# Ten partition sums by two rounded matmuls each, with decay levels issued in threes and some waits moved

## The diff under test

Ten of the sums over partitions take their squares as a rounded high part (a ScalarE copy) and a low part (a VectorE subtraction), and sum each by a rounded matmul with rounded ones. They are the norms before the first mixing layer, the memory attention and the second feed-forward layer, the first three heads of the recurrence, and the four heads of the differential attention. The levels of a head are issued at three places in threes, with four tiles in place of two. In each feed-forward layer the last block product of the seven-product part moves behind the third group of matmuls of the unit that follows; gate pair 2 takes other banks; three of four loads of a seven-product unit wait for an earlier event; and in several places VectorE's order of work changes.

```diff
+def gate_pair(j):
+    return 2 if j == 2 else j % 2
...
+SPLIT_NORMS = {S_MIX1: SQUARE_MIX1, S_ATT: SQUARE_ATT, S_FFN2: SQUARE_FFN2}
...
+        ones_r = at("ones_rounded", [P, P], F32R, arena + 100 * KB)
...
-        qk = [at(f"hgrn_qk{s}", ...) for s in range(2)]
+        qk = [at(f"hgrn_qk{s}", ...) for s in range(4)]
...
 # SyncE: loads of a seven-product unit
-                    if c < HEAD + 2:
-                        sp.wait_ge(w_lo_ready, gate_unit(base, c - 2) + 1)
-                    else:
-                        sp.wait_ge(w_lo_ready, seven_unit(base, c - 1, 0) + 1)
+                    sp.wait_ge(w_lo_ready, (gate_unit(base, c - 2) if c < HEAD + 2 else seven_unit(base, c - 2, 1)) + 1)
                     for slot, (src, odd) in ((1, (g, 0)), (3, (p_, 0)), (4, (p_, 1)), (0, (g, 1))):
+                        if slot == 0 and c >= HEAD + 2:
+                            sp.wait_ge(w_lo_ready, seven_unit(base, c - 1, 0) + 1)
...
 # TensorE
+            def sum_split(b, high, low_):
+                pe.matmul(bank[b][:, :], ones_r[:, :], high[:, :], start=True, stop=False)
+                return pe.matmul(bank[b][:, :], ones_r[:, :], low_[:, :], start=False, stop=True)
...
             def sum_over_partitions(g, b=7, w=0):
+                if g in SPLIT_NORMS:
+                    pe.wait_ge(square_lo, SPLIT_NORMS[g])
+                    sum_split(b, sumsq_hi, sumsq_lo).then_inc(sq_summed, 1)
+                    return
...
-                pe.wait_ge(w_lo_ready, seven_unit(base, TAIL, 0) + 1)
-                pe.wait_ge(p_copied, reads + READS)
-                product(4 if (TAIL - 1) % 2 == 0 else 0, 0, 0, A22, False).then_inc(unit_done, 1)
+                def last_product():
+                    pe.wait_ge(w_lo_ready, seven_unit(base, TAIL, 0) + 1)
+                    pe.wait_ge(p_copied, reads + READS)
+                    product(4 if (TAIL - 1) % 2 == 0 else 0, 0, 0, A22, False).then_inc(unit_done, 1)
+                return last_product
...
-                    if not first:
+                    if not first and j != 2:
                         pe.wait_ge(gu_scaled, 2 * (j + (h0 - 1)))
...
-                    hooks = {(0, 0, 1): lambda: sum_post(1), (1, 1, 2): sum_last}
+                    hooks = {(0, 0, 1): lambda: sum_post(1), (1, 1, 5): sum_last}
...
-                    gate_up(base + 1, 1, ..., {4 if f == 0 else 1: lambda: sum_over_partitions(sums)})
+                    gate_up(base + 1, 1, ..., {4: lambda: sum_over_partitions(sums)})
...
-                seven_products(f, base)
-                gate_halves(gate_unit(base, TAIL), TAIL, True, turn_first if tokens else None)
+                between = {(0, 2): seven_products(f, base)}
+                if tokens:
+                    between[1, 2] = turn_first
+                gate_halves(gate_unit(base, TAIL), TAIL, True, between)
...
-                hgrn_level(h, 0)
+                hgrn_levels(h, (0, 1, 2))
+
+            def hgrn_levels(h, levels):
+                for l in levels:
+                    hgrn_level(h, l)
...
             def hgrn_sum(h):
+                if h < HEADS - 1:
+                    pe.wait_ge(square_lo, SQUARE_O + h)
+                    sum_split(6, osq_hi, osq_lo).then_inc(o_summed, 1)
+                    return
...
                     if v == 5 + 2 * h:
-                        hooks[5] = then(hgrn_first, h)
-                        hooks[6] = then(hgrn_level, h, 1)
-                        hooks[7] = then(hgrn_level, h, 2)
+                        hooks[7] = then(hgrn_first, h)
                     if v == 6 + 2 * h:
-                        for l, part in ((3, 0), (4, 1), (5, 6), (6, 7)):
-                            hooks[part] = then(hgrn_level, h, l)
+                        hooks[6] = then(hgrn_levels, h, (3, 4, 5))
                     if v == 7 + 2 * h:
-                        hooks[0] = then(hgrn_level, h, 7)
-                        hooks[1] = then(hgrn_level, h, 8)
+                        hooks[1] = then(hgrn_levels, h, (6, 7, 8))
                     if v == 8 + 2 * h:
-                        hooks[3] = then(hgrn_sum, h)
+                        hooks[5 if h < HEADS - 1 else 3] = then(hgrn_sum, h)
...
             def map_sum(h):
-                pe.wait_ge(yb_sq, h + 1)
+                pe.wait_ge(square_lo, SQUARE_Y + h)
                 n = 8 + h
                 pe.wait_ge(map_pt, 3 * n + 3)
-                pe.matmul(bank[7][:, :], ones[:, :], ysq[:, :], start=True, stop=True).then_inc(yb_summed, 1)
+                sum_split(7, ysq_hi, ysq_lo).then_inc(yb_summed, 1)
...
-                    scores = hooks.get(2)
-                    hooks[2] = ... map_sum(h)
+                    scores = hooks.get(3)
+                    hooks[3] = ... map_sum(h)
...
 # ScalarE: the high parts, for example
+                if g in SPLIT_NORMS:
+                    act.wait_ge(sq_added, add_count(g, C - 1))
+                    act.copy(sumsq_hi[:, :], sumsq[:, :]).then_inc(square_hi, 1)
...
+                        if h < HEADS - 1:
+                            act.wait_ge(o_copied, 2 * h + 2)
+                            act.copy(osq_hi[:, :], osq[:, :]).then_inc(square_hi, 1)
...
-                    if g >= 2:
-                        act.wait_ge(qk_used, g - 1)
+                    if g >= 4:
+                        act.wait_ge(qk_used, g - 3)
...
 # VectorE: the low parts
+            def square_low(n, low_, full, high):
+                dve.wait_ge(square_hi, n)
+                dve.tensor_tensor(low_[:, :], full[:, :], high[:, :].bitcast(F32), ALU.subtract).then_inc(square_lo, 1)
...
-                    if j:
+                    if j < TAIL:
+                        if j:
+                            split_unit(gate_unit(base, j + 2))
+                        scaled_pair(f, base, j)
+                    else:
+                        scaled_pair(f, base, j)
                         split_unit(gate_unit(base, j + 2))
-                    scaled_pair(f, base, j)
...
-                add_v(TAIL - 1)
                 ...
                 dve.tensor_tensor(wlo[u % 2][:, 0:D], ...).then_inc(h_ready, 1)
+                add_v(TAIL - 1)
...
                 split_unit(b)
+                if f == 1:
+                    square_low(SQUARE_FFN2, sumsq_lo, sumsq, sumsq_hi)
...
             ffn_steps(0, U_FFN1, R_FFN1, lambda: beside_last(N_MIX1, named("mix_norm")))
+            add_down(0, U_FFN1, N_MIX1, named("mix_norm"))
+            split_unit(U_MIX1 + 1)
+            square_low(SQUARE_MIX1, sumsq_lo, sumsq, sumsq_hi)
             dve.wait_ge(small_exp, 1)
             ...
-            add_down(0, U_FFN1, N_MIX1, named("mix_norm"))
-            split_unit(U_MIX1 + 1)
...
+                if v in (7, 9, 11):
+                    square_low(SQUARE_O + (v - 7) // 2, osq_lo, osq, osq_hi)
...
             split_unit(U_ATT + 1)
+            square_low(SQUARE_ATT, sumsq_lo, sumsq, sumsq_hi)
...
             for v in range(MIX2_UNITS + 2):
+                if v - 5 >= 9 and (v - 5) % 2:
+                    square_low(SQUARE_Y + (v - 5 - 9) // 2, ysq_lo, ysq, ysq_hi)
                 if v not in (0, 1, 9, MIX2_UNITS - 1):
                     split_unit(U_MIX2 + v + 2)
```

More of the change, by code:

```diff
@@ L190 @@
 HALF = (slice(0, T // 2), slice(T // 2, T))
+SQUARE_MIX1, SQUARE_O, SQUARE_ATT, SQUARE_FFN2, SQUARE_Y = 1, 2, 5, 6, 7
+SPLIT_NORMS = {S_MIX1: SQUARE_MIX1, S_ATT: SQUARE_ATT, S_FFN2: SQUARE_FFN2}
 def half_count(half, c):
@@ L274, in two_blocks @@
         qdup = [at(f"map_qq{s}", [P, T], F32, sq_at + 4096 + 2048 * s) for s in range(2)]
+        sumsq_at = cursor[0]
         sumsq = sb("sum_squares", [P, T], F32)
+        sumsq_lo = at("sum_squares_lo", [P, T], F32R, sumsq_at)
+        sumsq_hi = at("sum_squares_hi", [P, T], F32R, sq_at)
         rstd = sb("rstd", [P, T], F32)
@@ L318, in two_blocks @@
         hsuf = at("hgrn_suffix", [P, T], F32, arena + 73 * KB)
-        qk = [at(f"hgrn_qk{s}", [P, T], F32, arena + (75 + 2 * s) * KB) for s in range(2)]
+        qk = [at(f"hgrn_qk{s}", [P, T], F32, arena + (75 + 2 * s if s < 2 else 91 + 2 * s) * KB + (s // 2) * 512) for s in range(4)]
         pt = at("hgrn_scores", [P, TT * 640], F32, arena + 79 * KB)
@@ L323, in two_blocks @@
         osq = at("hgrn_o_sq", [P, T], F32, arena + 91 * KB + 512)
+        osq_lo = at("hgrn_o_sq_lo", [P, T], F32R, arena + 91 * KB + 512)
+        osq_hi = at("hgrn_o_sq_hi", [P, T], F32R, sq_at + 6 * KB)
         orstd = at("hgrn_o_rstd", [P, T], F32, arena + 93 * KB + 512)
@@ L356, in two_blocks @@
         ysq = at("diff_y_sq", [P, T], F32, arena + 85 * KB)
+        ysq_lo = at("diff_y_sq_lo", [P, T], F32R, arena + 85 * KB)
+        ysq_hi = at("diff_y_sq_hi", [P, T], F32R, arena + 96 * KB)
         lastsq = at("last_squares", [P, C, T], F32, arena + 64 * KB)
@@ L361, in two_blocks @@
         lams = at("lam_tmp", [P, 64], F32, arena + 91 * KB)
-        assert arena_size >= 100 * KB
+        assert arena_size >= 100 * KB + 512
         def gain(name, c):
```

(67 more changed lines are left out.)

## The program it belongs to

```python
def rms_norm(x, g):
    return x * lax.rsqrt(jnp.mean(x * x, axis=-1, keepdims=True) + EPS) * g

def swiglu(h, w_gate, w_up, w_down):
    return (silu(h @ w_gate) * (h @ w_up)) @ w_down

# first block
x = x + 0.5 * swiglu(rms_norm(x, ffn1_norm), ...)
z = rms_norm(x, mix_norm) @ w_in                 # q, f, i, g, and the three parts of a convolution
o_h = hgrn2_chunkwise(q, 1 - f, zi, log(f))      # 4 heads, gated linear recurrence
o_h = o_h * rsqrt(mean(o_h * o_h, axis=-1) + EPS) * g_h * silu(zg)
x = x + concat([o_h, conv]) @ w_out
x = x + memory_attention(rms_norm(x, xattn_norm), mem)
x = x + 0.5 * swiglu(rms_norm(x, ffn2_norm), ...)
x = rms_norm(x, final_norm)
# second block: MoBA attention and differential attention (4 heads, each head's output normed), gates,
# then swiglu again, with norms before and after
```

## Baseline

| | |
|---|---|
| median of 3 runs | 1817.37 us (1816.39 to 1817.53) |
| profiled execution: time, span | 1816.87 us, 1815.1 us |
| granted TensorE clock, mean | 0.998 |
| TensorE matmuls (PE) | 1801.4 us busy, 99% of the span |
| TensorE weight loads (PEld) | 1589.1 us, 88% |
| VectorE (DVE) | 1357.2 us, 75% |
| ScalarE (ACT) | 940.8 us, 52% |
| GpSimd (POOL) | 149.0 us, 8% |

### Its profile

The page is one execution under the profiler, slowest core; times in us unless marked ns, Lnnn a source line. Parts: engine busy times, 40 slices in busy tenths (PEclk is TensorE's granted clock), DMA queues, the critical chain, the costliest instruction groups (busy, mean ns, idle before and its releaser), DMA issues.

```text
span 1815.1 us, 28159 instructions
## 1 busy us (share of the span) xinstructions
PE 1801.4 (99%) x11552; PEld 1589.1 (88%) x11552; DVE 1357.2 (75%) x1666; ACT 940.8 (52%) x1392; POOL 149.0 (8%) x130
## 2 busy tenths in 40 slices
PE   9999999999999999999999999999999999999998
PEld 7899999987778888889998998877888898999886
DVE  5888889956787555578878997655656488888899
ACT  6444456555444444435544755445665454454574
POOL 0000000124440200200000003000000000000000
PEclk9999999999999999999999999999999999999999
DMA  6233443432224222332344444433332322434444
GB/s 182 59 109 97 137 157 123 164 103 72 74 67 140 93 93 93 96 91 83 105 117 142 138 145 137 139 105 105 105 93 93 93 80 61 117 94 140 135 142 140
DMA packets 229147, 202.30 MB, mean 111 GB/s; under 512 B 9797, under 2 KB 194202, under 8 KB 229018
## 3 DMA queue, kind: packets, MB, share of 16 engines
q1 hardware_dynamic: 228320, 200.44, 35.8%
q10 hardware_dynamic: 698, 0.05, 0.0%
HBM read 189.97 MB, written 2.10 MB: 106 GB/s over the span
## 4 chain that ended last, share of the span: by engine, by line
PE 89%; DVE 5%; DMA 2%; ACT 1%; issue 1%; SPq 1%; DVEq 0%; ACTq 0%
PE bank L714 16%; PE bank L716 15%; PE bank L715 15%; PE bank L916 5%; PE bank L919 5%; PE bank L918 5%; PE bank L834 4%; PE bank L835 4%; PE bank L836 4%; PE bank L824 2%; PE bank L826 2%; PE bank L825 2%; PE bank L776 2%; PE bank L777 2%; PE bank L778 2%
## 5 line engine op out<-in xcount | busy, mean ns | idle before, releaser
L714 PE MATMUL bank<-n_hi,w_hi 128*128 128x512 f32 (+1 forms) x1167 | 463.9, 398 | 0.6 <-DVE w_lo L2222 0.3
L716 PE MATMUL bank<-n_hi,w_lo 128*128 128x512 f32 (+1 forms) x1167 | 449.2, 385 | 0.0
L715 PE MATMUL bank<-n_lo,w_hi 128*128 128x512 f32 (+1 forms) x1167 | 448.8, 385 | 0.0
L2222 DVE TENSOR_TENSOR w_lo<-w_raw,w_hi 128x2048 fp32r<-128x2048 f32 x89 | 205.8, 2312 | 191.4 <-ACT w_hi L1460 191.2
L916 PE MATMUL bank<-n_sums_hi,w_hi 128*128 128x256 f32 x1092 | 310.0, 284 | 2.4 <-ACT tmp L1617 1.7
L918 PE MATMUL bank<-n_sums_lo,w_hi 128*128 128x256 f32 x1092 | 309.1, 283 | 0.0
L919 PE MATMUL bank<-n_sums_hi,w_lo 128*128 128x256 f32 x1092 | 309.0, 283 | 0.0
L714 PEld LDWEIGHTS bank<-n_hi,w_hi 128*128 128x128 f32 x1167 | 219.9, 188 | 46.1 <-issue 4.5
L716 PEld LDWEIGHTS bank<-n_hi,w_lo 128*128 128x128 f32 x1167 | 219.6, 188 | 44.3
L1460 ACT CAST w_hi<-w_raw 128x2048 fp32r<-128x2048 f32 x89 | 169.8, 1907 | 169.8 <-PE bank L716 152.5
L715 PEld LDWEIGHTS bank<-n_lo,w_hi 128*128 128x128 f32 x1167 | 220.1, 189 | 42.5 <-issue 3.4
(11 more groups left out here) (407 smaller groups left out, 3467.9 us busy)
## 6 DMA issues: line engine op xcount, KB each, us to landing
w_raw<-in_w_in SPq DMA_DIRECT2D x68, 512.0 KB, 4.6
w_raw<-in_ffn_down SPq DMA_DIRECT2D x36, 512.0 KB, 4.0
w_raw<-in_ffn_gate SPq DMA_DIRECT2D x54, 256.0 KB, 3.8
w_raw<-in_ffn_up SPq DMA_DIRECT2D x54, 256.0 KB, 3.9
w_raw<-in_w_down SPq DMA_DIRECT2D x18, 512.0 KB, 3.9
w_raw<-in_ffn_gate SPq DMA_DIRECT2D x17, 512.0 KB, 4.1
w_raw<-in_ffn_up SPq DMA_DIRECT2D x17, 512.0 KB, 5.3
w_raw_extra<-in_ffn_down SPq DMA_DIRECT2D x16, 512.0 KB, 3.8
```

What stands on the lines that cost most here:

```text
L714: pe.matmul(acc, w_hi, x_hi, start=start, stop=False)
L715: pe.matmul(acc, w_hi, x_lo, start=False, stop=False)
L716: return pe.matmul(acc, w_lo, x_hi, start=False, stop=stop)
L2222: dve.tensor_tensor(wlo[par][:, :], raw[par][:, :], whi[par][:, :].bitcast(F32), ALU.subtract).then_inc(w_lo_ready, 1)
```

## Forecast, written ahead of the run

TensorE was taken to bound the kernel, busy for 99% of the span. Savings of 4.1 + 5.9 + 1.5 + 1.7 + 0.5 = 13.7 us, less about 1 us of waits, gave 1804.7 us, between 1798 and 1811.

## Timing with the edit

About level: a run takes 0.49% less time than it did.

| | before | after |
|---|---|---|
| median | 1817.19 us (1816.39 to 1817.53, 5 runs) | 1808.49 us (1805.93 to 1809.24, 5 runs) |
| ratio after to before | | 0.9951, 95% interval 0.9937 to 0.9964 |
| profiled execution, span | 1815.1 us | 1804.2 us |

What follows compares the result with a forecast made beforehand.

Steps and rivals of the forecast that it cites:

- What bounds the kernel: Whole kernel: TensorE busy for 99% of the span at full clock; ScalarE and VectorE have room for added copies and subtractions.
- The ten sums: Sums over partitions: a plain float32 one holds TensorE 0.86 us, two rounded ones about 0.45 us; ten save about 4.1 us.
- switches into float32 that six of the sums would lose: Six new sums standing alone in the rounded stream lose their switch into and out of float32: about 1.5 us less.
- strongest way to fail: Split sums' subtractions queue behind a 2.31 us VectorE weight split; ten such waits add 23 us, about 1828 us; slower: 0.03.
- The switches into float32: Recurrence levels: nine float32 entries a head become three, 24 fewer at about 0.25 us each, about 5.9 us less.
- about 1 us of waits against it: Groups of three levels now come before their third level is ready: about 1 us taken off the gain.
- The last block product: Behind the next unit's first matmuls, it should no longer wait for ScalarE's copies: 1.7 us less in all.
- The small moves: Bank for pair 2, sooner loads and reordered tails work on waits that hardly show: 0.5 us less.

## Looking back

### Why the forecast of about 13 us less came out as 8.7 us less

The forecast was 1804.7 us with a range from 1798 to 1811; measured were 1808.49 us. Faster was right and the time lies in the range, though in part by luck, as said below. The main cause of the shortfall is one of the ten sums, which made TensorE wait and then run slowly: 5.2 us lost at one place, more than all ten sums save (4.2 us).

- **What bounds the kernel.** TensorE was said to set the time, with room on the other engines. Its busy time fell from 1801.4 to 1789.4 us and stayed 99% of the span. This held for the kernel as a whole, but not for the stretch in the third head of the recurrence, where VectorE's queue was the later of the two (it was busy for 19.71 of the 20 us up to the sum).
- **The ten sums, forecast as 5.6 us less: the step that failed, in two ways.** First, the forecast added to 4.1 us for the matmuls themselves another 1.5 us for switches into float32 that six of the sums would lose. There was no such gain. From the dense matmul ahead of a sum to the second one behind it 1.32 us passed before and 0.90 us after, so a sum saves 0.42 us in all: the 0.86 us read for a plain sum already held its switch. Second, with all ten put back to plain float32 the kernel took 0.9957 of the time of the original, against 0.9951 for the changed one: the sums gave almost nothing. The cause is one of them. The third head's sum needs a low part from VectorE, and that subtraction stood behind a weight split of 2.29 us and two products of 1.28 us. TensorE waited 3.46 us for it and then ran at half its clock, with matmuls 0.43 us apart instead of 0.23 us. With nothing altered but the place of that one subtraction, ahead of the weight split, the wait vanished, the clock stayed full, and the dense matmul behind the sum and the next levels started at 524.28 instead of 529.51 us; the kernel took 1803.25 us. So the stall costs 5.2 us where it happens, and 4.0 us at the end, as the kernel without it waits 1.1 us for the convolution later on. The forecast had named this queueing as its strongest way to fail, but with a price of 2.3 us for each of ten sums. It was one sum, at a higher price. In the first two heads the same order of work did no harm; in the third, two convolutions had put VectorE behind, and the clock fell after the wait. That the convolutions made VectorE late is read from its timeline; no run moved them.
- **The switches into float32, forecast as 5.9 us less, with about 1 us of waits against it.** The price was about right: 1.50 us for six entries in the first head, 0.25 us each. The waits were put too low. In the second head 2.13 us pass from the dense matmul ahead of the first group to the second matmul behind it; in the third and fourth head, where the third level isn't ready, 3.11 and 3.19 us: 2.0 us lost, though the two waits are listed with 1.5 us. Net of such waits the levels gained 3.7 us in the kernel with plain sums, instead of 4.9 us. With the levels back at nine places the kernel took 0.9979 of the original's time, 5.1 us more than the changed one, with other waits in it.
- **The last block product, forecast as 1.7 us less.** It was too low: 2.3 us in the traces, 0.76 us in each feed-forward layer. A listed wait counts only the time in which no matmul is under way (the 3.46 us at the third head's sum run from the end of the last matmul's record, 521.16 + 0.39, to 525.01), while these matmuls start closer together than they last, so a listed wait of 0.6 us costs more in the stream.
- **The small moves, forecast as 0.5 us.** Far too low: matched matmul by matmul, nine places where only order and loads changed gained 0.2 to 0.9 us each, 4.0 us together. The forecast took these waits for ones that hardly show. Four of them stood in the list of TensorE's waits before, with 1.7 us in all, and the list after doesn't have them:

```profile
PE bank L916 <- DVE w_lo L2512: 0.3, 1, 0.3
PE bank L714 <- DVE w_lo L2261: 0.2, 1, 0.2
PE bank L1005 <- DVE sum_squares L3157: 0.6, 1, 0.6
PE bank L824 <- DVE h_last_lo L2296: 0.6, 1, 0.6
```

No run took these moves apart.

A sum of what was found, for the changed kernel: 4.2 us less by the sums and 5.2 us more by the stall, 3.7 us less by the levels net of their waits, 2.3 us less by the block product, 4.0 us less by the small moves: 9.0 us less. The profiled spans differ by 9.0 us once the 1.87 us at the start are left out, the medians by 8.7 us. Against the kernel with plain sums the changed one still comes out about even, since that kernel waits 1.4 us for the convolution and the changed one, held up before it, doesn't. Here lies the luck: the small moves gave 3.5 us more than forecast and hid part of what the stall took. With their 0.5 us the time would have been near 1812 us by an estimate from these figures, outside the range. The five times of the changed kernel spread over 3.3 us, those of the kernel before over 1.1 us; what makes them differ from one execution to the next stays open.

The price of a plain float32 sum fits a rule: the Trainium skill, page "FP8 and Floating Point Precision", section "TensorE Precision Notes", says that true float32 takes four passes through the array. The trace agrees: 0.86 us for the plain sum against steps of 0.23 us in the rounded stream is a factor of 3.8.

VectorE started the third head's subtraction only after the instructions ahead of it in its program, although its operand had been copied by 519.25 us. The Trainium skill, page "TensorE: Matmul & The Clock Gate", section "Architectural detail: the array is 16× 32×32, not 1× 128×128", calls ScalarE's and VectorE's queues strictly first in, first out, and the trace agrees, with 5 us between the copy's end and the subtraction's start.

### What to carry to other kernels

When work for the bounding engine is made cheaper by giving a second engine a small part of it, look up what stands ahead of that part in the second engine's program at every single place, against the moment at which the first engine arrives; nine cheap places and one late one can cancel out. Count a stall with what follows it, since the clock may fall behind it. Small products of another precision in a dense stream are better issued together: each entry and exit has its own price, and the price can be read from two neighbouring starts.

### What the runs showed of the hardware

- Two waits of TensorE in the middle of the kernel, of 3.5 us in the changed kernel and of 2.9 us in the one with the block product put back, were each followed by a stretch with matmuls 0.43 us apart instead of 0.23 us, the lower of the clock's two levels (1.2 against 2.4 GHz; granted 0.50 against 1.00). Behind waits of 0.7 to 1.4 us in the same layer of the other kernels the clock stayed at 1.00. That the wait was the cause is supported by the run that took away the wait alone and lost the slow stretch with it.
- The start of the kernel is another matter. In four of the six traces (the kernel before among them, from about 10.5 to 13.7 us) the first dense matmuls ran at the lower level too, behind waits of up to 1.3 us for the first loads; in the other two, with such waits of up to 0.9 us, they didn't. No run shows what decides it.
- Around the small level matmuls of this case, going from rounded matmuls to plain float32 ones and back costs about 0.25 us.
